# A hybrid attention and retention step: the far keys laid out over the partitions position by position

**Trace summary.** The page is one execution under the profiler, slowest core; times in us unless marked ns, Lnnn a source line. Parts: engine busy times, 40 slices in busy tenths (PEclk is TensorE's granted clock), DMA queues, the critical chain, the costliest instruction groups (busy, mean ns, idle before and its releaser), DMA issues.

```text
span 1010.7 us, 19785 instructions
## 1 busy us (share of the span) xinstructions
PE 942.0 (93%) x7032; PEld 870.6 (86%) x7032; DVE 556.4 (55%) x1015; ACT 338.7 (34%) x518; POOL 203.6 (20%) x171
## 2 busy tenths in 40 slices
PE   4999999999999999999999999989789999998992
PEld 4998999899989998977786787777659999998991
DVE  3348624953484449466755766776765333433248
ACT  4124403431342144324433533443455334333100
POOL 0037103601450154041041141032010000000003
PEclk9999999999999999999989999999969999999897
DMA  8995499459846965535844862863766887786972
GB/s 258 219 304 178 153 206 317 145 166 199 285 145 196 209 245 172 176 112 188 307 138 163 293 208 93 297 219 117 250 230 215 276 279 249 237 300 220 374 267 93
DMA packets 162514, 219.73 MB, mean 217 GB/s; under 512 B 8336, under 2 KB 136080, under 8 KB 160656
## 3 DMA queue, kind: packets, MB, share of 16 engines
q1 hardware_dynamic: 157776, 205.90, 66.4%
q0 software_dynamic: 4048, 11.02, 3.4%
q10 hardware_dynamic: 656, 2.36, 0.6%
HBM read 206.53 MB, written 100.01 MB: 303 GB/s over the span
## 4 chain that ended last, share of the span: by engine, by line
PE 74%; DVE 12%; issue 7%; POOL 4%; DMA 2%; ACT 1%; DVEq 0%; SPq 0%; POOLq 0%; ACTq 0%
PE bank L734 18%; PE bank L736 17%; PE bank L735 17%; PE bank L1011 4%; PE bank L729 4%; PE bank L764 3%; PE bank L846 2%; DVE wl L1411 2%; DVE part_l L1637 2%; PE bank L1056 2%; PE bank L1047 1%; DVE scoresp L1486 1%; DVE fsum L1542 1%; DMA xn<-in_x_prompt_dram 1%; PE bank L1080 1%
## 5 line engine op out<-in xcount | busy, mean ns | idle before, releaser
L734 PE MATMUL bank<-xh,wh 128*128 128x288 f32 x640 | 192.6, 301 | 3.3 <-DVE vn L1475 2.9
L734 PE MATMUL bank<-wh,xh 128*128 128x256 f32 x640 | 187.5, 293 | 3.5 <-DVE wl L1411 3.0
L736 PE MATMUL bank<-xh,wl 128*128 128x288 f32 x640 | 189.6, 296 | 0.0
L735 PE MATMUL bank<-xl,wh 128*128 128x288 f32 x640 | 189.5, 296 | 0.0
L736 PE MATMUL bank<-wh,xl 128*128 128x256 f32 x640 | 183.1, 286 | 0.0
L735 PE MATMUL bank<-wl,xh 128*128 128x256 f32 x640 | 182.9, 286 | 0.0
L1411 DVE TENSOR_TENSOR wl<-raw,wh 128x1024 fp32r<-128x1024 f32 (+1 forms) x104 | 128.2, 1268 | 48.1 <-ACT wh L1185 38.1
L734 PEld LDWEIGHTS bank<-wh,xh 128*128 128x128 f32 x640 | 124.7, 195 | 6.4 <-issue 3.6
L1185 ACT ACTIVATE wh<-raw 128x1024 fp32r<-128x1024 f32 (+1 forms) x104 | 101.6, 1018 | 82.6 <-PE bank L764 40.4
L734 PEld LDWEIGHTS bank<-xh,wh 128*128 128x128 f32 x640 | 121.3, 190 | 7.0 <-DVE vn L1475 6.3
L735 PEld LDWEIGHTS bank<-wl,xh 128*128 128x128 f32 x640 | 124.6, 195 | 1.2
(11 more groups left out here) (212 smaller groups left out, 1776.4 us busy)
## 6 DMA issues: line engine op xcount, KB each, us to landing
raw<-in_w_in_dram SPq DMA_DIRECT2D x128, 256.0 KB
cslot<-in_cache_kv_w_dram SPq DMA_DIRECT2D x32, 1024.0 KB, 6.2
out_dram<-in_cache_kv_w_dram SPq DMA_DIRECT2D x32, 1020.0 KB, 9.7
out_dram<-in_cache_kv_w_dram SPq DMA_DIRECT2D x12, 2040.0 KB, 10.4
far<-in_cache_kv_w_dram SPq DMA_DIRECT2D x32, 512.0 KB, 10.3
raw<-in_w_in_dram SPq DMA_DIRECT2D x16, 512.0 KB
out_dram<-in_cache_kv_w_dram SPq DMA_DIRECT2D x3, 2720.0 KB, 18.8
out_dram<-in_cache_kv_w_dram SPq DMA_DIRECT2D x16, 504.0 KB, 4.8
```

The costliest lines, as they stand in the source:

```text
L734: pe.matmul(out, lhs[0](k), rhs[0](k), start=(k == 0), stop=False)
L735: pe.matmul(out, lhs[0](k), rhs[1](k), start=False, stop=False)
L736: last = pe.matmul(out, lhs[1](k), rhs[0](k), start=False, stop=(k == n - 1))
```

**Timings so far.**

| what | us |
|---|---|
| profiled execution, its own time | 1012.44 |
| its span | 1010.7 |
| outside the span | 1.7 |
| median of the 3 runs (lowest, highest) | 1012.44 (1008.75, 1015.41) |
| PE busy | 942.0 (93%) |
| DVE busy | 556.4 (55%) |
| ACT busy | 338.7 (34%) |
| POOL busy | 203.6 (20%) |

**Task.**

```python
for g, (w, d) in enumerate(A_GROUPS):              # ((128, 1), (512, 4), (2048, 16))
    nk = w // d + 1
    dist = jnp.arange(nk, dtype=jnp.int32) * d
    idx = buf_lens[g] + t0 + jnp.arange(qb)[:, None] - dist[None, :]
    ...
    s = (jnp.einsum('bqhd,bqkhd->bhqk', qblk[:, :, g], kg) * scale
         - slopes[g][None, :, None, None] * dist...)
```

**Change tried.** The order of (b, n, q) over the 128 partitions of far, qdup, qrow and fsum is turned from "b n q" to "q b n". Partition p now holds q = p div 16 and (b, n) = p mod 16, so the DMA for one q writes 16 partitions that lie side by side. DVE writes qdup with other strides, fsum goes to fscr in the order of the partitions, and the DRAM tensor fscr gets the shape (H, P, 64). The bytes of fscr lie in the same order as before, and its reader in stage B reads the same rows.

```diff
-        fscr = nc.dram_tensor("fscr", (H, DEC_T, 2 * DEC_B, 64), F32, kind="Internal").ap()
+        fscr = nc.dram_tensor("fscr", (H, P, 64), F32, kind="Internal").ap()
...
-                    sp.dma_start(far[q:P:DEC_T, :, :], src[q, :, :, 0, bass.ds(h * DH, DH)])\
+                    sp.dma_start(far[q * 16:(q + 1) * 16, :, :], src[q, :, :, 0, bass.ds(h * DH, DH)])\
                         .then_inc(far_in, 16)
...
-                src = fscr.rearrange("h q x m -> (h q) (x m)")
+                src = fscr.rearrange("h (q b n) m -> (h q) (b n m)", q=DEC_T, n=2)
...
-                pool.dma_start(fscr[bass.ds(h, 1)].rearrange("h q x m -> x q (h m)"), fsum[:, :]).then_inc(far_out, 16)
+                pool.dma_start(fscr[bass.ds(h, 1), :, :].rearrange("h p m -> p (h m)"), fsum[:, :]).then_inc(far_out, 16)
...
-                                dve.tensor_scalar(qdup[:, :].rearrange("p (b n q) -> p b n q", q=DEC_T, n=2)[:, :, n, :],
+                                dve.tensor_scalar(qdup[:, :].rearrange("p (q b n) -> p b q n", q=DEC_T, n=2)[:, :, :, n],
                                                   b[:, 0:NS].rearrange("p (b q) -> p b q", q=DEC_T), SCALE, None, ALU.mult)
```

**Predicted.** PE, busy 942.0 of 1010.7 us, was taken as the bound, with new waits for chunk 4 behind slower far loads. 1012.44 + 64.5 for waits + 8 for the clock = 1085 us, range 1035 to 1114.

**After the run.** Run time went up by 6.1%.

The changed kernel takes 1074.4 us (median of 4 runs, 1070.6 to 1079.5) against 1013.4 us for the kernel before. The ratio is 1.061, with a 95% interval from 1.057 to 1.065: 61 us slower. The profiled execution took 1073.6 us, its span is 1071.9 us.

The account below looks back on a forecast made before the run.

Parts of the forecast that it names:

- What bounds the kernel, and the cover: Stage A: PE is bound; chunk 4 may land 0.3, 1.95, 3 and 3 us later in heads 0 to 3 unseen.
- the 3 us: Cover taken for heads 2 and 3 each: DVE idles over 2 us, plus time in hand before ACT comes.
- The rate of a block: Far loads into 16 neighbouring partitions: 100 GB/s instead of 176, so a batch takes 21.0 us instead of 11.9.
- my middle values: Two bounds for a block's rate: 88 GB/s, half the present far rate, and about 102, a quarter of 410 from the stores.
- The sum for a head: Chunk 4 lands 18.2 us later; less cover, PE waits 17.9, 16.25, 15.2 and 15.2 us, 64.5 in all.
- The clock: Each new PE pause is followed by half-speed clock: 2 us a head, 8 us in all (bounds 0 and 12).
- The delays of both batches add: SP's queue: each far batch takes 9.1 us more, so chunk 4 lands 18.2 us later in each head.
- qdup, fsum and fscr at nothing: DVE's strided qdup copies and the fsum store were counted as no cost; doubled copy time would be 1.4 us.
- Reads set the far rate: Rival: reading from the cache sets the 176 GB/s, so time stays 1012 us; chance 0.15 shared with a faster block.
- The engines spread out: Rival: DMA engines running ahead find the next block free, batches run at perhaps 130 GB/s, 1044 us; chance 0.13.
- Proportional to the partitions: Rival: a block runs at 47 GB/s, a batch takes 44.6 us, 1278 us; chance 0.05 with otherwise much slower.

Follow-up runs that it names:

- Runs 7 and 10: Kernel before, far loads still 16 partitions eight apart: 7 reads near cache rows, 1012.3 us (1.001); 10 issues the far loads from POOL's queue, 1045.7 us (1.035).
- runs 5 and 6: Changed kernel with only one far batch writing blocks, the other step 4: 5 second batch, 1043.8 us; 6 first batch, 1043.3 us; both ratio 1.033.
- run 2: Changed kernel with only the far loads back on 16 partitions eight apart; qdup, fsum and fscr keep the new order: 1010.8 us, ratio 1.002.
- run 8: Changed kernel, blocks of 16, with far loads reading near cache rows (4 KB apart, pieces 256 KB apart): 1070.6 us, ratio 1.059.

**Why the prediction came out as it did.**

The forecast was 1085 us in 1035 to 1114; measured were 1074.4. The mechanism held, from the partitions to the rate, the queue, chunk 4 and PE. Two terms of the sum were off in opposite directions, and that they partly cancel is luck: 72.5 us were forecast for stage A, 64.9 were measured. By its steps:

- *What bounds the kernel, and the cover.* Right for heads 0 and 1. In head 1 chunk 4 came 13.7 us later and PE waited 11.9 us, so 1.8 us were covered where 1.95 had been read. PE's waits appeared at L1448, as said, four times, but of 7.2 to 12.9 us and not of some 16. In heads 2 and 3 the idle time of DVE ahead of its read of unit 15 was this before (head 2; the same 2.25 us in head 3):

```profile
266.34 0.46 DVE L1450 TENSOR_SCALAR qt<-bank 128x288 f32<-128x288 f32 x1 [2.25 <-PE bank L736]
```

  The rest of the 3 us, a margin ahead of ACT, had no row.
- *The rate of a block.* The term that was mis-sized. I took 100 GB/s; 108 to 112 was measured, above both of my middle values (88 and 102). At 112 a batch takes 2.097/0.112 = 18.7 us, not 21.0, so a head's delay in the queue is 13.6 us and not 18.2. The value of 88, half of the comb's rate, rested on the comb being held by the partitions alone. Runs 7 and 10 show that it is not: it reaches about 190 GB/s there. A quarter of the rate of the stores over all partitions, 102, was the better scale. The table in the section of the Trainium skill that the prediction names (SBUF — State Buffer, "Door 1: The DMA port swizzle (why [64,N] ≈ [32,N])") has a row for partitions 0 to 15, with 104 GB/s for a load of 1 MiB and some 109 for very large ones over four ports. The prediction used the map of that section and not this row; the run's 112 is 3% above the larger figure.
- *The sum for a head.* With 13.6 us the prediction's own sum gives 15.3 us for head 0 (13.6 less 0.3, plus 2 for the clock), 13.7 for head 1 and 12.6 for heads 2 and 3, 54 us in all. Measured were 19.7, 14.5, 15.2 and 15.5, together 64.9. So a second term was too small, in the other direction: the part of the delay that reaches PE. In heads 2 and 3 the rate of 109 and 108 GB/s, if the second batch runs like the first, makes the delay 14.7 and 15.0 us, as measured (14.8 and 15.1), and DVE's 2.25 us are the whole cover. In head 0 chunk 4 came 17.3 us later, and why it is not 13.6 there stays open. Head 0 also had a second pause at chunk 3 (8.0 us). As the prediction says, it is a part of the later one, since the two waits (15.2 us) and the clock loss between them already make up the 17.3 us less the cover.
- *The clock.* Right in kind, and nearly in size: 11.1 us for five pauses, where 8 us for four stand in the sum.
- *The delays of both batches add.* Right: runs 5 and 6 cost the same, 33 us each, and both batches together 61.
- *qdup, fsum and fscr at nothing.* Right: run 2 is within 3 us of the kernel before.
- *Small slips.* The four larger stores in the earlier trace rows peak at 394 to 431 GB/s, not 400 to 431, and at 130 GB/s a batch takes 4.2 us more, not 4.3. Neither moves the forecast.
- *The rivals.* "Reads set the far rate" is out by run 8, where other reads leave the block's rate and the loss as they are, though something on that side has a small share in the comb's rate. "The engines spread out" expected 130 GB/s; 112 is between it and the forecast, and no run tells how much of the 112 is due to DMA engines running apart. "Proportional to the partitions" (47 GB/s) is out.

**What to carry to other kernels.**

For a load into 16 partitions it matters which ones: give them a step of 2 or more, and the rate is that of a comb over the whole range; side by side it is a third lower. Before a transfer is made slower, add up what stands behind it in its queue and how long the first reader of that can wait; here four heads in which the weights came 14 to 17 us later cost 61 us, since the cover was some 2 us a head at most and each pause costs some clock as well. Moving a slow transfer to another queue is no cure by itself: its packets may be larger, and then the small packets of the other queue get the small share.

**What was not expected of the hardware.**

The same far load went in 512-byte packets from SP and mostly in 4 KB packets from POOL (1.05 MB in 289 packets). While both queues had work they got the same number of packets, 289 and 291 in 10 us, and the weights an eighth of the bytes. That move cost 35 us with the comb, and some 36 us on top of the loss of the blocks. And a set of 16 partitions with step 2, inside one quarter of the range, took in 176 GB/s, the same as step 8, while 16 neighbours took in 112.
